# Block two's steps between its last expert gather and the woven network, packed six rows tighter

## What was changed

The network starts at row 290 instead of 296. The steps ahead of it move closer together: the pooling windows (`x_d`), the pooling projection (`x_y`), the second norm and its transposes, and the copy of the halo. Several now follow the step that they need by one row instead of two. `BORDER` stays.

```diff
-    UP, NUM, DEN = 296, 9, 4
+    UP, NUM, DEN = 290, 9, 4
     BORDER = (512, 517, 521, 534)
-    ABOUT = ((3, 219, 278, 284), (2, 266, 282, 288))
+    ABOUT = ((3, 219, 276, 280), (2, 266, 279, 283))
...
-        if r in (271, 272, 274, 275):
+        if r in (271, 272, 273, 274):
...
-            self.window_pe(pe, "x_d", (271, 272, 274, 275).index(r), BANDS[2:4], lambda b: P.pmix.hr[b], 256)
+            self.window_pe(pe, "x_d", (271, 272, 273, 274).index(r), BANDS[2:4], lambda b: P.pmix.hr[b], 256)
...
-        for name, rows, dT in (("c_d", (153, 154, 158, 159), self.dT), ("x_d", (273, 274, 276, 277), self.xdT)):
+        for name, rows, dT in (("c_d", (153, 154, 158, 159), self.dT), ("x_d", (272, 273, 274, 275), self.xdT)):
...
-            if r == turned + 6:
+            if r == turned + 5:
                 ac.wait_ge(*P.at("x_turned", b, 1))
...
+            if r == pooled + 2:
+                self.groups_dv(dv, "x_y", b, self.xgp, self.xAr)
             if r == pooled + 3:
-                self.groups_dv(dv, "x_y", b, self.xgp, self.xAr)
-            if r == pooled + 4:
                 dv.wait_ge(*V.now())
                 e.tensor_tensor(P.x[:, b], P.x[:, b], self.xAr, ADD).then_inc(*V.up("x_pooled", b))
...
-            if r == turned + 6:
+            if r == turned + 5:
                 dv.wait_ge(*P.at("x_turned", b, 0))
...
-        if r == 297:
+        if r == 289:
             dv.wait_ge(*P.at("free", "x_turned", 2, 1))
```

## The program it belongs to

```python
act = jax.nn.gelu(jnp.einsum('td,ted->te', h_blk, down[i_blk]), approximate=False)
return jnp.einsum('te,ted->td', act * g_blk, up[i_blk])      # end of block one
...
y = _pool_mixer(h, pool_w[j], pool_b[j], pool_scale[j])      # block two, first layer
...
x = x + g1 * y
x = x + g2 * _conv_ffn(_modulate(_rmsnorm(x, norm_w[i, 1]), sh2, sc2),
                       ffn_w_up[i], ffn_conv_w[i], ffn_conv_b[i], ffn_w_down[i])
...
def _conv_ffn(h, w_up, conv_w, conv_b, w_down):
    u = h @ w_up
    up = jnp.pad(u, ((0, 0), (1, 1), (0, 0)))
    u = up[:, :-2] * conv_w[0] + up[:, 1:-1] * conv_w[1] + up[:, 2:] * conv_w[2] + conv_b
    a, v = jnp.split(u, 2, axis=-1)
    return (jax.nn.silu(a) * v) @ w_down
```

## Where the time went without the edit

| | |
|---|---|
| median time of 3 runs | 3785.42 us (3785.0 to 3788.5) |
| the profiled execution's own time | 3776.86 us |
| its span | 3774.9 us |
| mean granted TensorE clock | 0.952 |
| TensorE busy | 3334.5 us (88%) |
| VectorE busy | 2409.5 us (64%) |
| ScalarE busy | 1115.2 us (30%) |
| chain that ended last, TensorE share | 54% |

### One profiled run, no edit

The page is one execution under the profiler, slowest core; times in us unless marked ns, Lnnn a source line. Parts: engine busy times, 40 slices in busy tenths (PEclk is TensorE's granted clock), DMA queues, the critical chain, the costliest instruction groups (busy, mean ns, idle before and its releaser), DMA issues.

```text
span 3774.9 us, 59546 instructions
## 1 busy us (share of the span) xinstructions
PE 3334.5 (88%) x24177; PEld 1910.5 (51%) x24177; DVE 2409.5 (64%) x4781; ACT 1115.2 (30%) x2905; POOL 1014.4 (27%) x1021
## 2 busy tenths in 40 slices
PE   7998899899998876665557999999999998999998
PEld 4556666788876322121122333233368854468863
DVE  3865635687857767588777777763444147457765
ACT  2442212444422332333334334432222023410000
POOL 1024410345420333333332333332200000034442
PEclk8999999999999999778888999999999999999999
DMA  4157630000024999999999999999824421012233
GB/s 183 45 193 254 226 112 23 2 11 3 3 85 156 403 415 417 405 413 416 406 413 354 370 379 369 366 359 371 317 105 145 134 72 46 1 67 90 90 123 144
DMA packets 146412, 800.88 MB, mean 212 GB/s; under 512 B 13934, under 2 KB 33773, under 8 KB 62812
## 3 DMA queue, kind: packets, MB, share of 16 engines
q0 software_dynamic: 76048, 543.64, 36.5%
q1 hardware_dynamic: 68940, 251.34, 18.3%
q10 hardware_dynamic: 1152, 2.10, 0.1%
HBM read 794.92 MB, written 2.10 MB: 211 GB/s over the span
## 4 chain that ended last, share of the span: by engine, by line
PE 54%; DVE 12%; DMA 10%; ACT 4%; issue 1%; POOL 0%; DVEq 0%; ACTq 0%; POOLq 0%
PE bank L104 19%; PE bank L2705 8%; PE bank L3147 8%; DMA row<-in_experts,idxs 7%; PE bank L3163 4%; PE bank L4237 3%; DMA wring<-in_experts,idxs 3%; DVE row L2907 2%; PE bank L3939 2%; PE bank L2668 1%; PE bank L1108 1%; PE bank L1089 1%; DVE wring L2907 1%; PE bank L1880 1%; PE bank L1854 1%
## 5 line engine op out<-in xcount | busy, mean ns | idle before, releaser
L2705 PE MATMUL bank<-row,dg 64*64 64x512 f32 x2920 | 441.5, 693 | 197.5 <-ACT dg L2810 195.7
L2907 DVE CUSTOM_DVE_ANT_0 row<-row,bank 128x1024 f32<-128x1024 f32 x365 | 445.8, 1221 | 196.5 <-DMA row<-in_experts,idxs 159.2
L2974 POOL DMA_INDIRECT row<-in_experts,idxs x365 | 358.1, 981 | 723.8 <-PE bank L2705 679.0
L3147 PE MATMUL bank<-s_hid,wring 128*128 128x512 f32 x704 | 344.5, 616 | 0.0
L2705 PEld LDWEIGHTS bank<-row,dg 64*64 64x64 f32 x2920 | 98.7, 144 | 462.0 <-issue 460.8
L104 PE MATMUL bank<-hT,wring 128*128 128x256 f32 (+1 forms) x864 | 285.2, 490 | 3.1 <-ACT sq L898 3.0
L2801 ACT ACTIVATE act<-dots 128x2 f32<-128x2 f32 x256 | 51.9, 203 | 719.3 <-DVE dots L2907 704.4
L2705 PE MATMUL bank<-wring,dg 64*64 64x512 f32 x1176 | 176.5, 683 | 83.7 <-ACT dg L2810 82.2
L2974 POOL DMA_INDIRECT wring<-in_experts,idxs x147 | 144.8, 985 | 366.6 <-PE bank L2705 268.3
L3147 PEld LDWEIGHTS bank<-s_hid,wring 128*128 128x128 f32 x704 | 121.0, 189 | 221.0 <-issue 219.3
L2907 DVE CUSTOM_DVE_ANT_0 wring<-wring,bank 128x1024 f32<-128x1024 f32 x147 | 179.6, 1222 | 79.5 <-DMA wring<-in_experts,idxs 65.6
(11 more groups left out here) (731 smaller groups left out, 6378.8 us busy)
## 6 DMA issues: line engine op xcount, KB each, us to landing
wring<-in_ffn_up SPq DMA_DIRECT2D x66, 1024.0 KB, 4.8
wring<-in_ada_w SPq DMA_DIRECT2D x64, 1024.0 KB, 5.9
wring<-in_ffn_down SPq DMA_DIRECT2D x32, 704.0 KB, 4.0
wring<-in_ffn_w_down SPq DMA_DIRECT2D x20, 1024.0 KB, 6.1
wring<-in_w_in SPq DMA_DIRECT2D x7, 2048.0 KB, 7.9
wring<-in_peer_w_query SPq DMA_DIRECT2D x8, 1024.0 KB, 26.5
wring<-in_attn_w_qkv SPq DMA_DIRECT2D x3, 2048.0 KB, 7.7
row<-in_experts,idxs POOLq DMA_INDIRECT x365
```

What stands on the lines that cost most here:

```text
L2705: ins = e.matmul(ks[t][64 * half:64 * half + 64, :], self.dg[u % 4][p, 0:64], row[p, 1024 + half * 512:1536 + half * 512], start=(x == 0), ...
L2907: e.tensor_tensor_reduce(row, row, P.pairs[0], 1.0, 0.0, MUL, ADD, self.dots[:, g % 2, x:x + 1]).then_inc(*V.up("pg_dot", j))
L2974: e.indirect_dma_start(self.places[r], None, P.i["experts"], bass.IndirectOffsetOnAxis(ap=idu[:, b, j % 128:j % 128 + 1], axis=0)).then_in ...
L3147: ins = pe.e.matmul(self.ku, w[:, c, j * 128:(j + 1) * 128], self.hid[:, :, c, :], start=(c == 0), stop=(c == 7))
```

## Forecast, written ahead of the run

Gathers bind bare rows, TensorE woven rows; packed rows take 3.0 us, VectorE busier than TensorE. Network about 13 us earlier, six added rows 19.5 us: row 511 about 7 us later; minus 11.4 us tail: 3781 us, range 3774 to 3788.

## Timing with the edit

Run time stayed within half a per cent, up by 0.19%.

The kernel got slower: 3792.05 us against 3785.3 us (medians of 20 runs each), a ratio of 1.0019 with a 95% interval of 1.0011 to 1.0027. The profiled execution took 3790.9 us, its span is 3789.1 us, its mean granted TensorE clock 0.945.

What follows compares the result with a forecast made beforehand.

Steps and rivals of the forecast that it cites:

- three terms: Whole kernel: network starts about 13 us earlier, six added woven rows cost 19.5 us, the tail loses 11.4 us.
- six rows fewer ahead of the network: Stretch before the network: the six rows left out are worth 15.4 to 18 us.
- 4 us come back in waits: Packed stretch: the same work on six rows fewer returns 4 us, so the network starts about 13 us earlier.
- the margin of one row: Packed stretch: the margin between engines is cut to one row; its cost counted within the 4 us of waits.
- The way to the other side: Packed stretch: tighter handshakes cost about 12 us instead of 4, network only 5 us earlier, time about 3789 us.
- Six more woven rows: Loop behind the network's start: six rows change from bare to woven and cost 19.5 us.
- The tail: Behind row 511: 13 network steps leave the last segment, 22 to 9, removing 11.4 us, nearly all off the end.
- inside a pair of rows with a common coefficient step: Packed stretch: some VectorE pieces stand between an even row and the odd row whose dot product both coefficients need; unsized.

## Review

### Why the prediction was wrong

The prediction was 3781 us (about 4.5 us less), with a range up to 3788 us; measured were 3792.05 us, 6.8 us more than before. It summed three terms, and one of them was mis-sized. (By its rows the last segment of the tail would end at 2775.7 us, where the prediction says 2775.4; nothing hangs on it.)

**Main cause.** The change does two things at once: it packs the steps ahead of the network into six rows fewer, and for most of them it cuts the distance between a step and the one that it needs on another engine by one row. The second costs about 8 us. The run that shows it has the same packed positions and the same early network, with three distances put back to two rows: from a pooling window to its eviction, from the pooling projection to the product with it, and from the transposes to the modulation. It took 3780.18 us (ratio to before 0.9998, 0.9989 to 1.0007, against 1.0019, 1.0011 to 1.0027, with the change). From row 271 to row 290 it took 65.2 and 65.1 us in two profiles, where the change takes 74.3 us.

**The term that failed: six rows fewer ahead of the network are worth 15 to 18 us, and 4 us come back in waits.** Measured, the network started only 3.2 us earlier after row 0, and 2.7 us earlier counted from row 271. Against six bare rows at 2.57 us (15.4 us), 12.7 us of the latter were given back. The run with the three distances put back splits it: there 25 rows in 77.0 us became 19 rows in 65.2 us, 11.8 us saved of 15.4, so 3.6 us come back, close to the 4 us forecast. The shorter distances give back the other 9.1 us; the prediction named the margin of one row, and had it inside the same 4 us. The way to the other side that the prediction named, 12 us lost in waits of TensorE, VectorE and ScalarE for each other, is by its size what happened.

The 3.6 us are not the price of the denser work alone. In that run other distances are shorter than with the change: none instead of one row from a block's sum to the square of its norm (two before), and one instead of two from block 2's modulation to the network. So not the number of short distances decides, but where they stand. There ScalarE waited 6.89 us for the sum, and behind it the coefficient step found its dot product after 0.23 us more:

```profile
1974.58 1.06 ACT L3297 ACTIVATE x_Br<-x 128x1024 f32<-128x1024 f32 x1 [6.89 <-DVE x L3462]
...
1975.95 0.20 ACT L2801 ACTIVATE act<-dots 128x2 f32<-128x2 f32 x1 [0.23 <-DVE dots L2907]
```

So most of that wait cost nothing: the coefficient step could not have run sooner. What these distances cost in all was not measured by itself.

**How a distance of one row costs.** Each engine does its piece in program order between the rows. VectorE's dot product of the next row stands behind the piece. If that piece waits for TensorE's piece of one row before, VectorE no longer runs ahead of TensorE; ScalarE then has no dot product, and TensorE no coefficient. With the change, around block 3's pooling, the timeline has (VectorE, ScalarE, TensorE: start, length, work, and in brackets the idle time before it and who ended it):

```profile
1980.40 1.29 DVE L3372 TENSOR_TENSOR x_Ar<-bank,x_gp 128x512 f32<-128x512 f32 x2 [8.08 <-PE bank L104]
1981.83 1.22 DVE L2907 CUSTOM_DVE_ANT_0 row<-row,bank 128x1024 f32<-128x1024 f32 x1
...
1983.10 0.20 ACT L2801 ACTIVATE act<-dots 128x2 f32<-128x2 f32 x1 [8.60 <-DVE dots L2907]
...
1984.34 3.64 PE L2705 MATMUL bank<-row,dg 64*64 64x512 f32 x16 [3.98 <-ACT dg L2810]
```

Three engines stand still one after the other. VectorE waited 8.08 us for the projection, ScalarE 8.60 us for VectorE, TensorE 3.98 us for ScalarE. Before the change, with a row more between them, VectorE took up block 3's piece without any idle time, and block 2's after 4.11 us:

```profile
1975.31 1.29 DVE L3372 TENSOR_TENSOR x_Ar<-bank,x_gp 128x512 f32<-128x512 f32 x2
1976.74 1.22 DVE L2907 CUSTOM_DVE_ANT_0 row<-row,bank 128x1024 f32<-128x1024 f32 x1
...
1990.50 1.29 DVE L3372 TENSOR_TENSOR x_Ar<-bank,x_gp 128x512 f32<-128x512 f32 x2 [4.11 <-PE bank L104]
```

The sums over the stretch from row 271 to the network's start say the same. Waits of VectorE and ScalarE before the change (for whom, us in total, times, longest):

```profile
DVE x_Ar L3372 <- PE bank L104: 4.1, 1, 4.1
DVE s_hid L3475 <- PE bank L3231: 3.2, 1, 3.2
...
ACT s_hid L3305 <- PE bank L3231: 5.6, 2, 3.1
ACT x_dT L3278 <- PE bank L3121: 4.6, 2, 2.6
```

With the change:

```profile
DVE x_Ar L3372 <- PE bank L104: 10.9, 2, 8.1
DVE s_hid L3475 <- PE bank L3231: 6.1, 2, 4.3
...
ACT x_dT L3278 <- PE bank L3121: 12.1, 4, 5.1
ACT s_hid L3305 <- PE bank L3231: 9.3, 2, 5.5
```

With the three distances put back at the packed positions:

```profile
DVE x_Ar L3372 <- PE bank L104: 5.8, 2, 4.3
DVE s_hid L3475 <- PE bank L3231: 3.0, 1, 3.0
...
ACT x_dT L3278 <- PE bank L3121: 5.3, 3, 2.6
ACT s_hid L3305 <- PE bank L3231: 2.3, 1, 2.3
```

VectorE's waits for TensorE go from 7.3 to 17.0 us with the change and fall to 8.8 us, by about as much as row 290 comes sooner (9.1 us). A gather's place comes free with TensorE's sum, so the standstill reaches the DMA: its share in the stretch is 0.84 with the change, 0.94 with the distances put back, 0.95 before. Nothing makes it up: the bare rows ahead were bound by gathers (DMA share 1.01), and behind the network's start TensorE is busy for 390.56 of 400 us. On the chain of waits before the change, the stretch still held a gather that VectorE waited for, 9.49 us from issue to landing, the last 2.19 us of them with VectorE idle:

```profile
1961.49 9.49 DMA wring<-in_experts,idxs
```

That was the slack that took up a delay. With the windows' distance alone cut on the kernel before, the same gather stands on the chain with 6.48 us:

```profile
1967.47 6.48 DMA wring<-in_experts,idxs
```

It was issued 3.6 us later after row 0 and landed only 0.6 us later. In the chain of the change no gather is left there: from 1957 to 2031 us it runs only through the engines, as in its last part:

```profile
2008.07 1.91 PE bank L3231 x8
2010.01 1.50 ACT s_hid L3305 x4
2011.53 1.28 ACT L3300
2012.83 0.21 ACT x_st L3300
2013.06 0.17 DVE x_st L3469
2013.26 0.76 DVE h L3471
2014.16 1.22 DVE wring L2907
```

The 1.28 us at L3300 is a load of ScalarE's table for the square root of block 2's norm, right behind block 3's modulation. It is no price of the packing, since it stands on the chain before the change too:

```profile
2008.41 1.28 ACT L3300
```

With the modulation's distance put back, that load comes a row ahead of the modulation and is not on the chain; so a part of what that run gained may be the load's, and no run separates the two. The Trainium skill ("ScalarE: Activation LUTs", section "What ACT_TABLE_LOAD costs") gives about 1283 ns for it and about 1380 ns more for a drain. The trace agrees on the first. Of a drain it shows nothing: at another such load the work before ended at 1988.45 us and the load began at 1988.46 us.

**Where in the packing.** The distances of pooling sums and modulation made up 5.3 us of the 9.1 (with these alone put back row 290 came 69.0 us after row 271, and the kernel took 3785.27 us). The windows' distance made up the rest: put back as well it gave 3.8 us more, and packed alone on the kernel before it made rows 271 to 276 take 16.6 us instead of 13.6. Alone it no longer delayed row 296 by more than 0.4 us, because the gather of the chain came behind it. It hurts only where that slack is used up.

**The terms that held.** Six more woven rows: 19.5 us forecast, 19.8 measured. The tail: 11.4 us forecast, 10.3 measured (66.5 to 56.2 us), and TensorE waited in the last segment only for the same 0.92 us ahead of its last transposes as before. The 56.2 us hold 1.7 us of a short stretch at a granted clock of 0.5 (1.2 GHz, the lower of its two levels) from 2766.1 us (L3784 takes 9.11 instead of 7.37 us), and 1.9 us of a new wait of TensorE for VectorE ahead of L3784. With the network back at row 296 and the steps still packed, the tail was 66.5 us again and the kernel took 3794.89 us, 1.0032 times before. Against the change's 1.0019 that makes the early start worth some 5 us, as forecast a few, though the two intervals overlap. The packing that pays for it costs 10.2 us at row 296, counted from row 271 (87.2 against 77.0 us).

The change also loses 2.3 us between the network's start and the sixth row before the loop's end, and there the clock is the likely cause. The first 100 rows behind the network's start took 321.7 us against 323.6 before, the next 115 rows 377.6 against 373.4, and in these the trace of the change has two short stretches at a granted clock of 0.5 (from 2428 and from 2534 us). Three other traces with the network at row 290 have two such stretches there and took 377.5 to 377.6 us. The fourth, the first profile with the three distances put back, has neither and took 374.2 us; the second profile of that same kernel has both. So it differs between executions of one kernel.

**What fell or stays open.** That the waits hurt because they stand inside a pair of rows with a common coefficient step was an explanation of the mechanism, and it was not borne out: moved so that most stood behind odd rows, the kernel took 3789.33 us (1.0021, 1.0012 to 1.0031) and row 290 came 0.9 us later from row 271 than with the change. That edit shortened two other distances as well (block 3's sum to its square, block 2's modulation to the network), so it does not rule the idea out. The windows' distance alone raised the time by a ratio of 1.0013 (1.0004 to 1.0022), more than the 0.4 us at row 296 explain; that stays open.

### What to carry to other kernels

When steps of one chain are woven into a loop on several engines, count two things apart: how many rows the chain spans, and how many rows lie between a step and the step that waits for it on another engine. The first was close to free here while the engines had idle time (3.6 us given back of 15.4, some other distances cut shorter with it); the second is what lets an engine run ahead, and one row less at three kinds of step cost 9.1 us. Where a chain must be packed, give the rows to the waits that stand ahead of the loop's own work (here VectorE's next dot product): a wait of 6.89 us on ScalarE held up its coefficient step by no more than the dot product did. Before shortening such a distance, look on the chain of waits for the slack that hides it (here one gather of 9.49 us), and sum what all shortened distances will ask of it.

### What the runs showed of the hardware

The granted clock of the same program differs between executions: 0.98 in one profile and 0.94 in another from 1000 to 1236 us, with 6.0 us between the arrivals at the loop. That is nearly as much as the effect under study, so two profiles of this kernel are to be compared from a common row on, not by their spans. In the packed stretch a granted clock of 0.81 instead of 0.86, two profiles of one kernel, made TensorE busy for 45.37 us instead of 41.95 us and left the stretch as long as it was (65.1 and 65.2 us): where the engines wait for each other, the clock was hidden here.
